# Other lists of PSUM banks for the streams of a two-layer hybrid decoder

**Profile.** The page is one execution under the profiler, slowest core; times in us unless marked ns, Lnnn a source line. Parts: engine busy times, 40 slices in busy tenths (PEclk is TensorE's granted clock), DMA queues, the critical chain, the costliest instruction groups (busy, mean ns, idle before and its releaser), DMA issues.

```text
span 1774.5 us, 35360 instructions; the slowest of 8 cores (1761.2 to 1774.5 us)
## 1 busy us (share of the span) xinstructions
PE 1688.8 (95%) x11247; PEld 812.4 (46%) x11247; DVE 930.5 (52%) x1763; ACT 824.2 (46%) x1232; POOL 694.9 (39%) x851
## 2 busy tenths in 40 slices
PE   7879977998999999999999989999999999999999
PEld 6454434444444444444444444444444454444444
DVE  3575734546654475543665665656743355323433
ACT  2654523643666345663554535644454353553210
POOL 2473463456533373432745462457321242102100
PEclk9899999999999998999999999999999999999999
DMA  9947598697999789579894595254463237333344
GB/s 161 256 106 185 93 222 166 147 183 237 220 188 155 182 221 198 137 153 196 251 183 148 109 258 178 91 189 149 138 202 122 99 116 258 108 114 125 119 172 136
DMA packets 135296, 295.97 MB, mean 167 GB/s; under 512 B 7360, under 2 KB 79824, under 8 KB 128976
## 3 DMA queue, kind: packets, MB, share of 16 engines
q1 hardware_dynamic: 61200, 243.94, 42.7%
q0 software_dynamic: 73920, 49.77, 23.3%
HBM read 302.04 MB, written 66.06 MB: 207 GB/s over the span
## 4 chain that ended last, share of the span: by engine, by line
PE 80%; DMA 9%; issue 3%; DVE 2%; POOL 2%; ACT 2%; SPq 0%; DVEq 0%; ACTq 0%; POOLq 0%
PE ps L686 50%; PE ps L1002 15%; PE ps L758 5%; PE ps L778 5%; DMA s_fw<-w_in 3%; DMA s_fw<-ffn_w_down 2%; PE ps L855 1%; DMA s_mw<-wmix 1%; DMA wmix<-s_mw 1%; DVE s_h L1356 1%; DMA s_fw<-ffn_w_up 1%; POOL s_tb L1816 1%; DMA s_zx<-xspill 1%; ACT s_tr L1036 1%; DMA s_mw<-w_out 1%
## 5 line engine op out<-in xcount | busy, mean ns | idle before, releaser
L686 PE MATMUL ps<-s_h,s_fw 128*128 128x512 bf16 x2864 | 666.5, 381 | 5.5 <-DVE s_h L1356 3.2
L686 PEld LDWEIGHTS ps<-s_h,s_fw 128*128 128x128 bf16 x2864 | 268.0, 98 | 299.6 <-issue 13.8
L1036 ACT ACTIVATE s_tr<-ps,s_cF 128x1024 bf16<-128x1024 f32 (+3 forms) x334 | 297.1, 890 | 189.2 <-PE ps L758 163.1
L1002 PE MATMUL ps<-s_act,s_fw 128*128 128x512 bf16 x1408 | 331.1, 384 | 16.9 <-DMA s_fw<-ffn_w_down 10.3
L1637 DVE SCALAR_TENSOR_TENSOR s_sg<-s_sg,ps 128x512 f32<-128x512 f32 x176 | 120.6, 685 | 206.2 <-ACT s_sg L1219 205.9
L1219 ACT ACTIVATE s_sg<-ps 128x512 f32<-128x512 f32 x176 | 104.6, 596 | 234.0 <-PE ps L686 229.3
L1002 PEld LDWEIGHTS ps<-s_act,s_fw 128*128 128x128 bf16 x1408 | 131.9, 98 | 164.5 <-issue 26.0
L686 PE MATMUL ps<-s_h,s_mw 128*128 128x512 bf16 x848 | 200.5, 382 | 1.0 <-DVE s_tr L1375 1.0
L1643 DVE SCALAR_TENSOR_TENSOR s_act<-s_sg,ps 128x512 bf16<-128x512 f32 x176 | 120.9, 687 | 97.5 <-PE ps L686 94.0
L1784 POOL TENSOR_TENSOR s_tr<-s_tr,s_cB 128x256 bf16<-128x256 bf16 x96 | 66.0, 688 | 230.4 <-ACT s_tr L1036 230.1
L1648 DVE TENSOR_TENSOR s_x<-s_x,ps 128x512 f32<-128x512 f32 x128 | 86.8, 685 | 126.2 <-PE ps L1002 125.9
(11 more groups left out here) (226 smaller groups left out, 2070.3 us busy)
## 6 DMA issues: line engine op xcount, KB each, us to landing
s_fw<-wffn SPq DMA_DIRECT2D x84, 768.0 KB, 5.8
s_mw<-wmix SPq DMA_DIRECT2D x42, 1024.0 KB, 7.3
s_fw<-wffn SPq DMA_DIRECT2D x56, 704.0 KB, 5.2
s_fw<-wffn SPq DMA_DIRECT2D x28, 512.0 KB, 4.2
wffn<-s_fw SPq DMA_DIRECT2D x12, 768.0 KB, 6.3
xspill<-s_x SPq DMA_DIRECT2D x8, 1024.0 KB, 7.8
s_x<-xspill SPq DMA_DIRECT2D x8, 1024.0 KB, 8.1
s_mw<-wmix SPq DMA_DIRECT2D x14, 512.0 KB, 4.4
```

Source lines behind the costliest of these rows:

```text
L686: m = pe.matmul(out, lhs(k), rhs(k), start=k == 0, stop=k == 7)
L1002: mm = pe.matmul(ps[:, b, :], wd[:, j, c % 2 * 128:c % 2 * 128 + 128], actr[:, j, :], start=j == 0, stop=j == n - 1)
L1036: act.activation(PT[n % NPT][:, :, c0:c1], ps[:, at('s', n):at('s', n) + 2, c0:c1], AF.Exp, bias=cF[:, ali:ali + 1]).then_inc(s['exp'], 1)
```

**Old kernel.**

| | before |
|---|---|
| median of 3 runs | 1784.96 us (1771.93 to 2011.3) |
| the profiled execution | 1776.07 us |
| its span, slowest core | 1774.5 us |
| spans of the eight cores | 1761.2 to 1774.5 us |
| granted TensorE clock, by core | 0.980 to 0.985 |
| PE (TensorE) busy | 1688.8 us, 95% |
| DVE (VectorE) busy | 930.5 us, 52% |
| ACT (ScalarE) busy | 824.2 us, 46% |
| POOL (GpSimd) busy | 694.9 us, 39% |

**Reference program.**

```python
for i in range(2):
    h = rms_norm(x, norm1_w[i])
    pa, pb, pc, pd = jnp.split(h @ w_in[i], IN_SPLITS, axis=-1)
    ya = gmlp_mixer(pa, ...)        # gating: GELU, norm, 128x128 causal matrix, product
    yb = ssd_mixer(pb, ...)         # state space: conv, SiLU, chunked scan, gated norm
    yc = pool_mixer(pc, ...)        # trailing-window means, small matmul
    yd = diff_attn_mixer(pd, ...)   # attention: 4 heads, difference of two softmaxes, ALiBi
    mix = jnp.concatenate([ya, yb, yc, yd], axis=-1)
    x = x + mix @ w_out[i]
    h = rms_norm(x, norm2_w[i])
    x = x + (jax.nn.silu(h @ ffn_w_gate[i]) * (h @ ffn_w_up[i])) @ ffn_w_down[i]   # width 2816
```

**Modification.** Only the lists change. Trunk and gating have three single banks for four, the state space three for four from p = 1 on, SwiGLU eight for six before the last part (in another order), and the attention results, which need a pair, may use 6 and 7 as well as 4 and 5. The scores keep their one pair.

```diff
-TRUNK = [(4,), (5,), (0,), (1,)]
-GATING = [(0,), (1,), (2,), (3,)]
+TRUNK = [(4,), (5,), (0,)]
+GATING = [(1,), (0,), (3,)]
 SCORES = [(0, 1)]
-RESULTS = [(4, 5)]
+RESULTS = [(4, 5), (6, 7)]
 
 
 def state_banks(p):
-    return [(b,) for b in ((2, 3, 6, 7, 4, 5) if p == 0 else (2, 3, 4, 5))]
+    return [(b,) for b in ((2, 3, 6, 7, 4, 5) if p == 0 else (2, 3, 4))]
 
 
 def swiglu_banks(p):
-    return [(b,) for b in ((6, 7, 0, 1, 2, 3, 4, 5) if p == NP - 1 else (6, 7, 2, 3, 4, 5))]
+    return [(b,) for b in ((6, 7, 0, 1, 2, 3, 4, 5) if p == NP - 1 else (6, 2, 0, 7, 3, 1, 4, 5))]
```

**Effect.** The kernel now needs 0.64% less time.

The kernel with the new lists takes 1763.49 us in its profiled execution against 1776.07 us before. The ratio to the kernel before is 0.9936, with a 95% interval of 0.9908 to 0.9964, so it is faster by 0.64%. The plain medians over four runs each, 1793.24 us against 1779.94 us, say the reverse, because two of the new kernel's runs had the cores of one die at a granted clock of 0.84 to 0.95 and took 1822.29 and 1979.81 us; every ratio here leaves such runs out.

A forecast was written before the change was run, and what follows sets the result against it. The prediction took TensorE to bound the kernel; about a tenth of 51 + 35 + 58 = 144 us of idle and filler, rounded down to 13 us, would come back: 1774.5 - 13 = 1762 us, range 1735 to 1795 us.

The forecast's parts named there:

- TensorE bounds the kernel: Whole kernel: after 300 us TensorE is busy for 1439.7 of 1474.5 us; work stays the same, its four streams are reordered.
- The room: TensorE, most to win: 51 us idle in the first 300 us, 35 us idle after them, 58.5 us of filler matmuls.
- about a tenth of it: Whole kernel: about a tenth of 51 + 35 + 58 = 144 us comes back, 13 us after rounding down.
- No bank cures the first 300 us: First 300 us: granted clock at 0.93, waits for inputs and norms, which no bank cures.
- the weights that land late: Down projection: waits of 10.3 us for late weights, none of the lists' doing.
- The waits for exponentials: Attention scores: waits of 14.9 us for exponentials, none of the lists' doing, as scores keep their one pair of banks.
- SwiGLU's two more banks: SwiGLU, whose work fills the other streams' waits, gets eight banks for six; no separate size given.
- the second pair for results: Attention results may sit in banks 6 and 7 and leave 4 and 5 to the trunk; no separate size given.
- the lost banks of trunk, gating and state space: Each gives up one bank, which costs little at 1.73 us for a chain against 0.69 us for an eviction.
- The strongest way to a slower kernel: SwiGLU takes bank 0 or 1 ahead of scores: 2.4 us each, exposed for 20 of 334 score tiles, 1822 us.

**Why the prediction came out as it did.**

The size was right by luck, and the reasons only in part. The forecast was 1762 us with a range of 1735 to 1795 us; the profiled execution took 1763.49 us, and the ratio of 0.9936 makes 1763.1 us of a span of 1774.5 us.

**TensorE bounds the kernel, no work is added or removed, only the order moves.** Right, and it is the main cause of the measured 0.64%: the lists lead the greedy player to another order of turns. With the old order kept and 821 of 1350 tiles dealt to other banks the kernel took 0.9988 of the time before (0.9971 to 1.0006), so other single banks alone do not bring it. The time from one matmul's start to the next, at each shape's usual step, adds up to 1540.1 us of useful work before and after; idle and filler time fell from 221.8 to 210.8 us (means over cores).

**The room is 51 + 35 us of idle and 58 us of filler, and about a tenth of it comes back, 13 us.** The measured difference of idle and filler is 11.0 us and that of the slowest cores' spans 12.5 us. The tenth was a guess, not derived from any wait (and a tenth of 144 us is 14.4 us, not 13), so the hit is luck. The real account is 7.2 us less beside the attention of part 3, 5.2 us less beside that of part 4, 4.4 us less in the wait for the last second norm, and 4.1 and 1.6 us more in the first 618 us and between 972 and 1648 us.

**No bank cures the first 300 us, nor the weights that land late.** Right: TensorE was busy for 249.2 us of the first 300 us before and 250.1 us after, and the down projection waited 10.3 us and 9.0 us for weights.

**The waits for exponentials are none of the lists' doing, since the scores keep their one pair.** This step failed. They fell from 14.9 to 8.4 us. A wait is exposed only where nothing else is due on TensorE, and which stream is due is what the order decides. Between 660 and 700 us TensorE was busy for 36.5 us at a granted clock of 0.87 before and 38.7 us at 1.00 after. But the shorter wait alone is not the gain: with the four lists other than SwiGLU's it was 8.2 us and the kernel took 1.0057 of the time before. Of the 12.4 us beside the two attentions at most 5.1 us are clock, by the granted clock of the stretches; no run isolates that part.

**SwiGLU's two more banks and the second pair for results bring the gain; the lost banks of trunk, gating and state space cost little.** This failed too. With SwiGLU's list alone the kernel took 1.0211 of the time before, with the other four lists alone 1.0057, and with gating, results and state space alone 0.9972, while all five together take 0.9936. No sum of single effects gives that. With the new lists in force only up to 850 us of the player's time the whole gain is there, 0.9935.

**What makes one order better** is how the SwiGLU work, which fills the waits of the other streams, is spread. Letting four tiles of part 1 use two more banks removed 61 filler matmuls near 632 us and made the kernel 0.67% slower: SwiGLU of part 2 then ended 19.3 us before the output projection after the attention of part 3 began, and 194 filler matmuls stood there. In the kernel before and after it ends 31.3 and 30.6 us behind that start, so this balance tells why some orders are slower and not yet why the new one is faster. What the new order adds, as read from the traces and not isolated by a run, is that projections stand between the first scores of parts 3 and 4, and that more SwiGLU work is left behind the last second norm: 3.5 us before, 8.2 us after.

**The strongest way to a slower kernel** was SwiGLU on banks 0 or 1 ahead of the scores, at 1822 us. With SwiGLU's list alone it came to 1811.35 us, near in size. But the scores' idle time there was 12.8 us, less than the 16.8 us before; 11.2 us of it ended with exponentials, and no share stands with a reader of a SwiGLU tile. The filler, 194 matmuls from 800 to 900 us and 246 from 1640 to 1700 us, stands where SwiGLU had run out; and with the four other lists and no SwiGLU tile on banks 0 or 1 the same hole at 800 to 900 us holds 182. Whether the player also put scores later in the order because a SwiGLU tile held their banks was not counted.

What stays open is why gating, results and state space alone gain only 5 us where the player works out 11.0 us, and why the first 618 us lose 4.1 us. There the lower granted clock can have cost up to 27.9 us, against 21.6 us before, which is enough for the difference, but what lowers the clock more was not found.

**What to carry to other kernels.**

Where an order is made by a greedy player, a list of buffers is an input to the order, and its effect is to be tried as a whole: keep the order and change the buffers alone to learn which of the two counts. A stream that fills the waits of others is a stock; a bubble that is filled early with it may open a larger one at the end of the stream it serves, so look at who runs out first. With a pipelined TensorE measure the time between starts of matmuls, and count filler as idle time.

**What the runs showed of the hardware.**

The granted clock of TensorE fell inside the kernel and not only at its start. In the kernel before it stands at 0.50 from 675.8 to 686.0 us, the lower of its two levels, 1.2 GHz, after TensorE had idled for 0.86 and 1.97 us between scores; over the 40 us from 660 us on that makes a mean of 0.87. In the same 40 us of the kernel after it is 1.00. At the lower level a chain of eight 512-column matmuls took 3.41 us, at the upper one, 2.4 GHz, 1.73 us. The start-to-start steps at the upper level, 216 ns for 512 columns and 56 ns for 128, fit the 215.7 and 55.6 ns that the Trainium skill gives for the full clock (page "TensorE: Matmul & The Clock Gate", section "Wait — 56ns, not 53.3ns?").
